# Hybrid decoder step, layer B: the memory softmax is moved ahead of the new tokens' scores on VectorE, and ScalarE copies the doubled keys

### What does this kernel compute?

```python
def mem_attention(q, mk, mv):                       # both layers, prompt and samples
    b, t = q.shape[:2]
    s = jnp.einsum('bthd,bnhd->bhtn', q, mk.astype(jnp.float32)) * HEAD_DIM ** -0.5
    p = jax.nn.softmax(s, axis=-1)
    return jnp.einsum('bhtn,bnhd->bthd', p, mv.astype(jnp.float32)).reshape(b, t, X_WIDTH)

# inside nsa_sequence, for the 'selected' and the 'window' branch:
s_s = jnp.einsum('tgrd,tgmd->tgrm', qj, k_sel) * scale - sl * (tb - pos)
...
s_w = jnp.einsum('tgrd,wgd->tgrw', qj, w_rows[:, 0]) * scale - sl * dist[:, None, None, :]
```

### What was edited?

In layer B the memory softmax (exponential, sum, reciprocal, scaling) moves from slot 13 to slot 12, ahead of the copies of the sample queries. The transposes of the softmax weights move from slot 14 to slot 13, and the key transposes from slot 13 to slot 14. The eight copies of the doubled keys of the first branch move from VectorE to ScalarE (`twice_act`, in slot 14). Clearing `scp` and the new tokens' scores of the first branch move behind `compress_prompt_dve`. The tables of semaphore stages follow this order.

```diff
--- before.py
+++ after.py
@@ -45,16 +45,16 @@
     "proj_mm": (("g_mm", 3), ("qk_mm", 16), ("v_mm", 5), ("o_mm", 8), ("woa_mm", 8),
                 ("bg_mm", 3), ("bq_mm", 6), ("bkv_mm", 7), ("wob_mm", 8), ("mx", 20)),
     "turn_mm": (("set_mm", 17), ("cvh_mm", 1), ("cvo_mm", 4), ("bT_mm", 1), ("qks_mm", 1),
-                ("kn_mm", 2), ("kd_mm", 4), ("ms_pt1", 1), ("ke_mm", 4), ("om_mm", 6), ("ur_mm", 6), ("wt_mm", 1), ("xr_mm", 3)),
+                ("kn_mm", 2), ("ms_pt1", 1), ("kd_mm", 4), ("ke_mm", 4), ("om_mm", 6), ("ur_mm", 6), ("wt_mm", 1), ("xr_mm", 3)),
     "once_mm": (("mkT_mm0", 1), ("ms_pt0", 1), ("ms_o0", 1), ("ms_ot0", 1), ("gb_mm", 1), ("hn_mm", 1), ("hn_bc", 8), ("mkT_mm1", 1), ("qr_mm", 1), ("ms_o1", 1), ("ms_ot1", 1),
                 ("pc_s0", 1), ("pc_t", 1), ("pc_o", 1), ("im", 2), ("cm_t0", 1), ("cm_b0", 1), ("pct", 1), ("cm_t", 1), ("oc_mm", 1), ("cm_b", 1), ("cm_o", 1),
                 ("rt", 1), ("cum", 1), ("m_row0", 1), ("ux_t", 1), ("xt", 2), ("xw_mm", 1), ("f_mm", 6)),
 
     "proj_ev": (("woa_ev", 8), ("bq_ev", 6), ("bkv_ev", 7), ("wob_ev", 8)),
-    "turn_ev": (("set_ev", 8), ("cvo_ev", 4), ("kn_ev", 2), ("kd_ev", 8), ("om_ev", 6), ("ww_l", 6)),
+    "turn_ev": (("set_ev", 8), ("cvo_ev", 4), ("kn_ev", 2), ("kd_ev", 4), ("om_ev", 6), ("ww_l", 6)),
     "once_dve": tuple((n, KT if n in ("u0", "u2", "ul", "u4") else 1) for n in (
         "u0", "mt_s", "pre0", "ms_q0", "ms_d0", "bd0", "ms_p0", "ms_pte0", "ms_oc0", "bT_ev", "mixm0", "vsw", "qk_done", "n_s", "bd", "hsq0", "hsq", "den", "u2",
-        "bg_ev", "ms_q1", "q12", "ms_d1", "qr_ev", "ms_p1", "ms_pte1", "ms_oc1", "mixm1", "pc_d0", "pc_w", "pc_oe", "pz0", "pc_d", "pc_p", "imp", "sel", "pc_d1", "pc_p1", "imp1", "sel1",
+        "bg_ev", "ms_q1", "q12", "ms_d1", "ms_p1", "qr_ev", "ms_pte1", "ms_oc1", "mixm1", "pc_d0", "pc_w", "pc_oe", "pz0", "pc_d", "pc_p", "imp", "sel", "pc_d1", "pc_p1", "imp1", "sel1",
         "cm_d0", "cm_f0", "cm_g0", "pct_ev", "cm_d", "cm_f", "oc_ev", "cm_g", "mixT", "wo_l", "u4", "rank", "rt_d", "m_oh", "y_at",
         "m_ex", "f_w", "xh0", "xte0", "xh1", "xte1", "f_acc0", "f_acc1", "f_acc2", "f_ye1", "f_s0", "f_s1", "f_s2", "f_rc0", "f_y0", "f_rc1", "f_y1", "f_rc2", "f_y2")),
 
@@ -65,7 +65,7 @@
     "parts": (("ff_sp", 30), ("m_sp", 264)),
     "hidden": (("ff_h", 22), ("m_h", 44)),
     "gated": (("ff_si", 22), ("ww_h", 6), ("m_si", 44)),
-    "once_act": (("ms_e0", 1), ("o_si", 2), ("uh", 8), ("gates", 3), ("ms_e1", 1), ("pc_e0", 1), ("pc_te", 1), ("pc_e", 2),
+    "once_act": (("ms_e0", 1), ("o_si", 2), ("uh", 8), ("gates", 3), ("ms_e1", 1), ("ka_ev", 4), ("pc_e0", 1), ("pc_te", 1), ("pc_e", 2),
                  ("cm_e0", 1), ("cm_e", 1), ("wo_h", 1), ("rt_e", 1), ("m_blk0", 1), ("ux_e", 1), ("xsi0", 1), ("xhc0", 1), ("xsi1", 1), ("xhc1", 1), ("f_wt", 1), ("xye", 1), ("xw", 1), ("f_ye0", 1), ("f_ss0", 1), ("f_ss1", 1), ("f_rs0", 1), ("f_ss2", 1), ("f_rs1", 1), ("f_rs2", 1)),
 }
 STAGE = {}
@@ -842,11 +842,7 @@
                     for x in range(6):
                         m = tr(bank[6 + x // 4][0:TS, P * (x % 4):P * (x % 4) + P], qT[:, x, TP:NT], P)
                     m.then_inc(S("qr_mm"), 1)
-                if L and t == 13:
-                    pe.wait_ge(*done("qr_ev"))
-                    for n in range(4):
-                        twice(pe, tr, n, bank[(3, 4, 6, 7)[n]])
-                if t == 14:
+                if t == (13 if L else 14):
                     if L:
                         pe.wait_ge(*done("kn_ev", 2))
                     pe.wait_ge(*done(f"ms_p{L}"))
@@ -854,6 +850,10 @@
                         for r in range(2):
                             m = tr(bank[5][:, P * (2 * a + r):P * (2 * a + r) + P], pms[:, a, P * r:P * r + P], P)
                     m.then_inc(S(f"ms_pt{L}"), 1)
+                if L and t == 14:
+                    pe.wait_ge(*done("qr_ev"))
+                    for n in range(4):
+                        twice(pe, tr, n, bank[(3, 4, 6, 7)[n]])
 
             def values_s(part):
 
@@ -861,7 +861,7 @@
                     pe.wait_ge(S("ld_mvs"), 32 + 16 * L)
                     pe.wait_ge(*done(f"ms_pte{L}"))
                     if L:
-                        pe.wait_ge(*done("kd_ev", 4))
+                        pe.wait_ge(*done("ka_ev", 4))
                 cols = slice(256 * part, 256 * part + 256)
                 for r in range(2):
                     for s in range(TS // 2):
@@ -893,9 +893,15 @@
                                  bc(kvS[:, 2 + 2 * br, :].rearrange("p (g d) -> p g d", g=NKV), 2, GRP), ALU.mult))
             link(V.tensor_reduce(new_s[:, br, :], qprod.rearrange("p (h d) -> p h d", h=NQ), AX.X, ALU.add, negate=True))
 
+        def twice_act(act, link, f, n, b):
+
+            act.wait_ge(*done("kd_mm", n + 1))
+            link(f(kdup[0:HD, n // 4, n % 4, :], b[0:HD, 0:TP], ACT.Copy), signal=False)
+            link(f(kdup[HD:P, n // 4, n % 4, :], b[0:HD, 0:TP], ACT.Copy), "ka_ev")
+
         def twice_dve(dve, link, V, n, b):
 
-            dve.wait_ge(*(done("kd_mm", n + 1) if n < 4 else done("ke_mm", n - 3)))
+            dve.wait_ge(*done("ke_mm", n - 3))
             link(V.tensor_copy(kdup[0:HD, n // 4, n % 4, :], b[0:HD, 0:TP]), signal=False)
             link(V.tensor_copy(kdup[HD:P, n // 4, n % 4, :], b[0:HD, 0:TP]), "kd_ev")
 
@@ -960,15 +966,14 @@
                 if L and t == 12:
                     dve.wait_ge(*done("kn_mm", 2))
                     link(V.tensor_copy(hconst, bank[5][0:HD, 0:2]), "kn_ev")
+                    dve.wait_ge(*done(f"ms_e{L}"))
+                    link(V.tensor_reduce(sm, pms, AX.X, ALU.add))
+                    link(V.reciprocal(sm, sm))
+                    link(V.tensor_tensor(pms, pms, bc(sm, 2, NMEM), ALU.mult), f"ms_p{L}")
                     dve.wait_ge(*done("qr_mm"))
                     link(V.tensor_copy(qrow[:, 0:512], bank[6][0:TS, :]))
                     link(V.tensor_copy(qrow[:, 512:TOK], bank[7][0:TS, 0:TOK - 512]), "qr_ev")
-                    link(V.memset(scp, 0.0))
-                    new_scores(link, V, 0)
-                if L and t == 13:
-                    for n in range(4):
-                        twice_dve(dve, link, V, n, bank[(3, 4, 6, 7)[n]])
-                if t == 13:
+                if not L and t == 13:
                     dve.wait_ge(*done(f"ms_e{L}"))
                     link(V.tensor_reduce(sm, pms, AX.X, ALU.add))
                     link(V.reciprocal(sm, sm))
@@ -1014,9 +1019,12 @@
                     if b >= 2:
                         act.wait_ge(S("ms_s"), o + b - 1)
                     link(f(mksT[:, b % 2, :], bank[6 + b % 2][:, :], ACT.Copy), "ms_k")
-                if t == 13:
+                if t == (12 if L else 13):
                     act.wait_ge(*done(f"ms_d{L}"))
                     link(f(pms, pms, ACT.Exp), f"ms_e{L}")
+                if L and t == 14:
+                    for n in range(4):
+                        twice_act(act, link, f, n, bank[(3, 4, 6, 7)[n]])
 
             return slot
 
@@ -1079,14 +1087,14 @@
                 if s == BRANCH["mul"]:
                     multiply_prompt(pe, mm)
                 if 4 <= s < 8:
-                    pe.wait_ge(*done("kd_ev", s))
+                    pe.wait_ge(*(done("kd_ev", s - 4) if s > 4 else done("ka_ev", 4)))
                     twice(pe, tr, s, bank[6])
                 if s == BRANCH["keys"]:
                     compress_keys(pe, mm, 0)
                 if s == BRANCH["values"]:
                     compress_values(pe, mm, 0)
                 if s == BRANCH["scores"]:
-                    pe.wait_ge(*done("kd_ev", 8))
+                    pe.wait_ge(*done("kd_ev", 4))
                     pe.wait_ge(S("kve"), 1)
                     for i in range(2):
                         for h in range(NQ):
@@ -1845,6 +1853,8 @@
                              "bkv_ev" if c == 2 else None)
                 beside(t)
             compress_prompt_dve(dve, link, V)
+            link(V.memset(scp, 0.0))
+            new_scores(link, V, 0)
             w = scp[:, :, :, 0:15]
             mp, lp = (small[:, a:a + 24].rearrange("p (i h) -> p i h", i=2) for a in (192, 216))
```

### Where does the old version spend its time?

One profiled execution on the slowest core, in us unless ns is written; L12 is line 12 of the kernel. 1 busy time (PEld: TensorE's weight loads), 2 busy tenths in 40 slices (PEclk: granted clock), 3 DMA queues, 4 the chain that ended last, 5 costly groups with the idle time before them and its releaser, 6 DMA issues.

```text
span 1896.3 us, 28470 instructions
## 1 busy us (share of the span) xinstructions
PE 1797.9 (95%) x10392; PEld 1432.7 (76%) x10392; DVE 1289.6 (68%) x1772; ACT 891.4 (47%) x1235; POOL 79.0 (4%) x107
## 2 busy tenths in 40 slices
PE   7999988999999899999987988999999999999998
PEld 5665657999875477777754676888888888888774
DVE  4543777887433475768653365888889888888866
ACT  2123211000011156767544334787877877787653
POOL 0100010000110000000000001000000000000020
PEclk9999979999999798989989887999999999999999
DMA  6523455776783333333759464999999999999880
GB/s 207 189 89 85 98 125 165 248 269 174 202 293 120 124 117 115 115 108 110 277 199 377 150 212 145 364 397 368 372 371 384 384 369 367 383 394 368 303 315 29
DMA packets 191914, 449.43 MB, mean 237 GB/s; under 512 B 12115, under 2 KB 77903, under 8 KB 190426
## 3 DMA queue, kind: packets, MB, share of 16 engines
q1 hardware_dynamic: 183042, 405.31, 60.1%
q0 software_dynamic: 8768, 42.76, 7.0%
HBM read 433.40 MB, written 29.38 MB: 244 GB/s over the span
## 4 chain that ended last, share of the span: by engine, by line
PE 75%; DVE 5%; issue 3%; ACT 2%; DMA 1%; SPq 1%; DVEq 0%; ACTq 0%
PE bank L2714 68%; PE bank L2717 7%; ACT arena L3284 1%; SPq L2568 1%; DMA arena<-in_cache_nsa 1%; DVE arena L1732 1%; DMA ring<-in_cache_nsa 0%; ACT ring L3284 0%; DMA ring<-in_w_moe_gu 0%; DVE ring L2250 0%; DVE uT L2989 0%; DVE rtmp L2985 0%; DVE arena L900 0%; DVE uT L1732 0%; DVE arena L1670 0%
## 5 line engine op out<-in xcount | busy, mean ns | idle before, releaser
L2714 PE MATMUL bank<-arena_r 128*128 128x448 f32 (+2 forms) x3066 | 746.7, 354 | 9.4 <-DVE uT_r L3255 4.6
L2714 PEld LDWEIGHTS bank<-arena_r 128*128 128x128 f32 x3066 | 558.7, 189 | 69.0 <-issue 12.4
L2049 DVE TENSOR_TENSOR ring_r<-ring,arena_r 128x1792 fp32r<-128x1792 f32 (+1 forms) x198 | 399.9, 2049 | 58.3 <-ACT arena_r L3284 57.2
L3284 ACT ACTIVATE arena_r<-ring 128x1792 fp32r<-128x1792 f32 (+2 forms) x204 | 344.3, 1705 | 144.7 <-PE bank L2714 133.6
L3284 ACT ACTIVATE arena<-bank 64x256 f32<-64x256 f32 (+11 forms) x416 | 176.5, 434 | 362.9 <-PE bank L2714 201.4
L2714 PE MATMUL bank<-arena 128*128 128x256 f32 (+16 forms) x1486 | 254.1, 365 | 7.3 <-ACT arena L3284 4.0
L2714 PE MATMUL bank<-ring_r,arena_r 128*128 128x448 f32 (+1 forms) x770 | 225.6, 374 | 0.0
L2714 PEld LDWEIGHTS bank<-arena 128*128 128x128 f32 (+9 forms) x1486 | 163.6, 165 | 68.3 <-issue 42.7
L2049 DVE TENSOR_TENSOR arena_r<-arena,arena_r 128x1792 fp32r<-128x1792 f32 (+1 forms) x66 | 126.9, 1936 | 55.6 <-ACT arena_r L3284 54.2
L2714 PE MATMUL bank<-arena_r,ring_r 128*128 128x264 f32 x576 | 164.3, 285 | 0.0
L2714 PEld LDWEIGHTS bank<-ring_r,arena_r 128*128 128x128 f32 x770 | 144.6, 188 | 20.1
(11 more groups left out here) (449 smaller groups left out, 1697.8 us busy)
## 6 DMA issues: line engine op xcount, KB each, us to landing
ring<-in_w_moe_gu SPq DMA_DIRECT2D x132, 896.0 KB, 7.0
ring<-in_w_moe_d SPq DMA_DIRECT2D x55, 1024.0 KB, 6.9
ring<-in_cache_nsa SPq DMA_DIRECT2D x176, 256.0 KB, 4.6
arena<-in_w_moe_gu SPq DMA_DIRECT2D x44, 896.0 KB, 6.7
ring<-in_w_ffn_gu SPq DMA_DIRECT2D x22, 1024.0 KB, 7.6
arena<-in_cache_nsa SPq DMA_DIRECT2D x80, 256.0 KB, 5.7
ring<-in_w_in_a SPq DMA_DIRECT2D x8, 1536.0 KB, 7.5
ring<-in_w_ffn_d SPq DMA_DIRECT2D x8, 1408.0 KB, 7.0
```

The costliest lines, as they stand in the source:

```text
L2049: V.tensor_tensor(unit_low(c), unit_slot(c), unit_high(c), ALU.subtract).then_inc(S("m_sp"), 1)
L2714: return nc.tensor.matmul(out, lhsT, rhs, start=first, stop=last, **kw_)
L3284: return nc.scalar.activation(out, in_, fn, **kw_)
```

### How fast was the old version?

| | before |
|---|---|
| time, median of 3 | 1896.99 us (1895.79 to 1902.0) |
| the profiled execution | 1898.09 us, span 1896.3 us |
| busy share of the span: PE, PEld, DVE, ACT, POOL | 95%, 76%, 68%, 47%, 4% |
| granted clock of TensorE, mean of the span | 0.954 |
| chain that ended last, by engine | PE 75%, DVE 5%, issue 3%, ACT 2%, DMA 1% |

### Did it help?

Run time stayed within half a per cent, down by 0.29%.

| | before | after |
|---|---|---|
| time, median of 20 each | 1895.93 us (1888.83 to 1902.0) | 1890.23 us (1882.68 to 1895.18) |
| the profiled execution | 1898.09 us, span 1896.3 us | 1891.54 us, span 1889.8 us |
| busy: PE, DVE, ACT | 1797.9, 1289.6, 891.4 us | 1797.1, 1286.2, 894.5 us |
| granted clock, mean of the span | 0.954 | 0.958 |

The ratio after/before is 0.9971, with a 95% interval from 0.9959 to 0.9983: 5.5 us less (3.2 to 7.8). The change made the kernel faster.

The account below looks back on a forecast made before the run. TensorE was taken to bound nearly the whole span, but to wait for VectorE's queue where the change acts. The terms -5.4 + 0.4 - 1.0 = -6.0 us gave 1891.0 us, range 1887.0 to 1895.5.

Parts of the forecast that it names:

- Step "ScalarE begins the prompt's pieces 5.4 us earlier": Prompt compression: after its eight key copies ScalarE starts the pieces at about 650.8 us instead of 656.26, 5.4 us earlier.
- Step "0.4 us for late PSUM copies": From 660 to 670 us: VectorE gets 2.6 us of clearing and scores back, charged 0.4 us for late PSUM copies.
- Step "with the idle gap nearly closed the clock comes back about 3 us earlier relative to the work, worth 1.0 us": TensorE's clock, at 0.50 until around 663 us, returns some 3 us earlier relative to the work, worth about 1 us.
- Rival: the clock as the cause: Follow-up theory: the gain is TensorE's clock, kept at 1.2 GHz by idle time; no chance was given.
- Side step "the cached rows should arrive in time": Cached rows, streaming at 403 GB/s until 655 us, should arrive in time for the earlier work; no cost charged.
- The feared slower case: Compression loop: clock stays at 0.50 for another 20 us of TensorE work, costing 10 us, about 1901 us; slower: chance 0.07.
- The step "it should carry to the end": Behind the changed part: what follows is gated by TensorE's progress, so the 6.0 us gain should carry to the end.

### Why the prediction held, and what in it did not

**Outcome.** The forecast was 1891.0 us (1887.0 to 1895.5), 6.0 us less than before; measured was 1890.23 us against 1895.93, 5.5 us less by the ratio (3.2 to 7.8). The changed stretch by itself, from VectorE's first copy of the samples' new keys and values to its first addition of the compressed prompt keys, lost 4.84 us (32.96 to 28.12 us); the rest of the difference lies within the scatter of the executions, and that the whole time came nearer to the forecast than the stretch did is luck.

**Main cause.** TensorE no longer waits for a softmax that stood last in VectorE's in-order queue. Before, it sat idle for 6.25 us ahead of the softmax transposes, although ScalarE's exponential had ended at 643.96 us, over 10 us before they could start; VectorE first worked through 2.6 us of clearing and scores and 3.5 us of key copies. After the change the wait is 0.68 us, and the transposes start 6.79 us into the stretch instead of 14.98. The Trainium skill, in "PSUM — Partial Sum Buffer", section "Engine vs sequencer instructions", says that VectorE's queue is strictly first in, first out; the trace agrees, since the softmax's sum began only at 652.89 us, right behind the last copy.

**The parts overlap; neither carries the gain alone.** With the new order alone, and the copies on VectorE, the stretch lost 2.49 us (to 30.47); with ScalarE's copies alone it lost 3.46 us (to 29.50). Together that would be 5.95 us, but the change has 4.84, although it also ran 7 us less at 1.2 GHz than the new order alone did. With the order new, the copies come behind the softmax, and their place on VectorE cost only 0.58 us up to the third step of cached rows. With the order old, their 3.5 us stand in the way one for one.

**Step "ScalarE begins the prompt's pieces 5.4 us earlier": right in kind, and two small misses offset each other.** ScalarE's copies took 0.40 us each (eight in 3.17 us where they ran by themselves), against 0.41 estimated. But ScalarE began the pieces 11.79 us into the stretch instead of 16.59, only 4.80 us earlier. The forecast had VectorE start on the softmax when the exponential ends (4.30 us into the stretch). In VectorE's queue a small copy stood ahead of it, which waited for the 64 matmuls of 128x1, and the softmax's sum began 5.03 us in; those matmuls took 4.93 us after the change and 4.36 before, as the clock fell earlier in them. TensorE still reached the third piece 5.25 us earlier (12.40 us in, not 17.65): before, it had waited there for VectorE's copies, now for ScalarE's. That 5.25 is so near to 5.4 is partly luck.

**Step "0.4 us for late PSUM copies": too small.** The clearing and the scores, 2.6 us, were moved to just ahead of VectorE's first copies of the cached rows. I took VectorE's idle share of a 10 us stretch as room for them; but the first copy is wanted at the start of that stretch, and TensorE waited 1.4 us for it. With the scores put back behind the copies of the sample queries, ahead of two waits of VectorE of 1.6 us each, the stretch fell by another 1.44 us, to 26.68. So that part of the change costs 1.44 us of what the rest gains.

**Step "with the idle gap nearly closed the clock comes back about 3 us earlier relative to the work, worth 1.0 us": the size fits, the cause is not shown.** The clock fell to 1.2 GHz under the 128x1 matmuls in both kernels. It came back 2.4 us before the third step of cached rows where it had come back 0.6 us behind it, 3.0 us earlier relative to the work. But with the new order alone TensorE's wait for the softmax was as short (0.68 us), and the clock came back 3.9 us behind that step, later than before. So closing that wait did not by itself bring the clock back; what sets its return stays open here. It was worth 1.03 us: between the first and the third step of cached rows the work, without the wait for VectorE, took 3.00 us instead of 3.74, and from there to the end of the stretch 9.77 instead of 10.06. With the scores put back, the part of the stretch behind the first cached rows took 12.75 us instead of 13.80; TensorE did the same work there with the same waits, so that 1.05 us is the clock again.

**The sum.** In the forecast's terms the stretch lost 5.23 us up to the first cached rows (forecast 5.4), gained 1.42 for the wait for VectorE (forecast 0.4) and lost 1.03 by the clock (forecast 1.0): -4.84 us, where -6.0 was forecast. The one term clearly off is the wait for VectorE.

**Rival: the clock as the cause.** Filling TensorE's idle gap of the kernel before with 40 extra transposes brought the clock back to 1.00 early (0.89 in the mean of the stretch, against 0.69) and left the order alone. The softmax transposes started no earlier (15.09 us into the stretch against 14.98), and the stretch lost 2.39 us. So in the stretch the clock can't make the main effect, but it is no trifle: with the new order alone, where it happened to stay low for longer, 1.77 us of the gain were lost to it. The Trainium skill, in "TensorE: Matmul & The Clock Gate", section "Terms", prices throttled time at its length times one minus the clock's share. By that rule the 13.7 us less of low clock in this run (20.4 to 6.7) would be an estimated 6.9 us. The measurement decides: 2.39 us, the cost of the added transposes included. TensorE spent much of that time waiting, and its wait for the softmax ended no earlier.

**The same rival in whole times.** There the filled kernels came down as well: to 0.9980 (0.9963 to 0.9998) with 24 extra transposes and 0.9986 (0.9970 to 1.0003) with 40. The granted clock recorded with each execution separates the causes. Its mean is 0.9567 over 70 executions of the kernel before, 0.9585 over the 20 after the change, 0.9594 and 0.9607 over the 12 each with the gap filled. A straight line of time against clock, fitted with one slope to all kernels, gives about 1.5 us for each 0.001. At the same clock the changed kernel is 2.8 us shorter than the kernel before (1.8 to 3.8), and the filled ones are 1.6 us (0.3 to 2.8) and 2.8 us (1.5 to 4.1) longer. So the filled kernels came down with the clock alone, and the change did not. About half of the change's 5.5 us goes with its higher clock. Part of that is the closed wait itself, since it was idle time at 1.2 GHz: 4.84 us less of it raises the mean by 0.0013, an estimated 2 us on that line. How much of the rest is chance isn't shown.

**Side step "the cached rows should arrive in time": just so.** After the change their transposes start 13.93 us into the stretch. With the scores put back they start at the same 13.93 us, released by a DMA that took 7.26 us to land. TensorE waited only 0.28 us for it; an earlier start of the work ahead would meet that bound next.

**The feared slower case**, a low clock for another 20 us of work, did not come about as a loss. In the 120 us behind the stretch the clock was in fact lower after the change (0.90 against 0.93, some 7 us more at 1.2 GHz), but over the whole span it rose from 0.954 to 0.958.

**What stays open.** Whole times didn't separate the parts of the change: ScalarE's copies alone gave 0.9969 (0.9950 to 0.9987), no worse than the change's 0.9971, the new order alone 0.9983 (0.9963 to 1.0004), and the variant with the shortest stretch 0.9977 (0.9959 to 0.9994). So what each part is worth rests on one trace each. The step "it should carry to the end" isn't shown in a trace: around the stretch the same code took 4.25 us more ahead of it and 5.91 us less behind it. Where the clock falls differs between executions, and a single trace for each variant does not show its distribution.

### What carries over to other kernels?

Where an engine with spare time stands on the path, look at what is queued ahead of the operation that releases the bottleneck, and put that operation as soon behind its input as it can go; handing the same work to another engine then adds little (0.58 us here up to the third step of cached rows, against 3.46 us for the stretch in the old order). Work that nobody waits for belongs where its engine would wait anyway, and not just ahead of the next PSUM copy: its idle share over a stretch says nothing of when the first of those copies is due. Two gains on the same wait do not add up.

### What was not expected of the hardware?

The clock fell to 1.2 GHz in all eight traces under the 64 matmuls of 128x1, 2 to 3 us into the stretch, before the wait began, and with TensorE shown busy (5.78 us of the 6.00 us from 644.25 to 650.25 us after the change, at a clock of 0.67). And the low clock was cheap here: with the gap filled by 40 transposes, 13.7 us less of it gave back 2.39 us. TensorE was waiting in much of that time (busy for 11.5 us of the 20 us from 643 to 663 us before the change).
